# Seven block products for eight in part of an up-projection, with weight sums made by GpSimd

### What is the reference?

```python
for l in range(DEPTH):                      # DEPTH = 2
    ...
    x = x + jnp.concatenate([y_a, y_b, y_c], axis=-1) @ w_out[l]
    h = rmsnorm(x, ffn_norm[l])
    u = h @ ffn_w_up[l]                     # 1024 -> 2 * 2816
    a, bv = u[..., :D_FF], u[..., D_FF:]
    a = causal_dwconv(a, ffn_conv_w[l], ffn_conv_b[l])   # 3 taps
    x = x + (jax.nn.silu(a) * bv) @ ffn_w_down[l]
```

### What was edited?

In 8 of the 22 pairs of each layer (f = 5, 7, ..., 19, all in slot 1) the pair is computed as a 2x2 by 2x2 block product with seven block products in place of eight. The rows of the result are the two halves of the pair, its columns are two halves of the tokens (256 each), and the inner dimension of 1024 is split into two of 512. Each block product is 4 blocks of k times 3 matmuls of 128x256. It needs three sums of weight blocks for each such pair and a fourth that is written over a block of w_raw, made by four GpSimd additions of 128x512, and four sums of token blocks, made once a layer by VectorE during pairs 0 to 3. VectorE joins the seven products. Further, the hidden tiles are kept as float32 and split into high and low parts behind the up-projection's fast pairs, and the scaling of the second half by the norm's factor moves behind the down-projection.

```diff
+FAST_FROM, FAST_TO = 5, 19
+FAST = (FAST_TO - FAST_FROM) // 2 + 1
...
-        hid_hi, hid_lo = at("hid_hi", 0, [P, KF, S], F32R), at("hid_lo", 44, [P, KF, S], F32R)
+        hid = at("hid", 0, [P, KF, S])
+        hid_hi, hid_lo = at("hid_hi", 44, [P, KF, S], F32R), at("hid_lo", 0, [P, KF, S], F32R)
+        y_blk = at("y_blk", 44, [P, 768])
+        sums, u2 = at("sums", 40, [P, 3, 256]), at("u2", 43, [P, 256])
+        s_raw, s_lo, s_hi = at("s_raw", 44, [P, 3, 4, P]), at("s_lo", 44, [P, 3, 4, P], F32R), at("s_hi", 50, [P, 3, 4, P], F32R)
+        t_hi = at("t_hi", 56, [P, 4, 4, 256], F32R)
+        t_raw, t_lo = at("t_raw", 72, [P, 4, 4, 256]), at("t_lo", 72, [P, 4, 4, 256], F32R)
-        gain_sq = rms_f
+        gain_sq = at("gain_sq", 88, [P, S])
...
+                for n in range(FAST):
+                    f = FAST_FROM - 2 + 2 * n
+                    if n == 0:
+                        pool.wait_ge(sem("t_sum"), upto(pool, "t_sum", 16))
+                    pool.wait_ge(sem("tile_done"), upto(pool, "tile_done", T_UP + 2 * f + 2))
+                    pool.wait_ge(sem("w_loaded1"), upto(pool, "w_loaded1", 16 * (sum(n_dma[1::2][:C_UP // 2]) + f + 3)))
+                    pool.tensor_tensor(s_raw[:, 0], raw1[:, 0:4, 0:P], raw1[:, 4:8, 0:P], ALU.add).then_inc(sem("s_sum"), 1)
+                    pool.wait_ge(sem("s_sum"), upto(pool, "s_sum", 4 * n + 1))
+                    pool.tensor_tensor(raw1[:, 0:4, 0:P], raw1[:, 0:4, 0:P], raw1[:, 0:4, P:2 * P], ALU.add).then_inc(sem("s_sum"), 1)
+                    pool.tensor_tensor(s_raw[:, 1], s_raw[:, 0], raw1[:, 0:4, P:2 * P], ALU.add).then_inc(sem("s_sum"), 1)
+                    pool.wait_ge(sem("s_sum"), upto(pool, "s_sum", 4 * n + 3))
+                    pool.tensor_tensor(s_raw[:, 2], s_raw[:, 1], raw1[:, 4:8, P:2 * P], ALU.add).then_inc(sem("s_sum"), 1)
...
+                def fast_pair(i, n):
+                    f = 2 * i + 1
+                    t = T_UP + 2 * f
+                    own = (slice(256, 512), slice(0, 256))
+                    wh, wl = slot_view(w_hi, 1, KD), slot_view(w_lo, 1, KD)
+                    block = lambda k0, row: lambda k: (wh[:, k0 + k, row * P:row * P + P], wl[:, k0 + k, row * P:row * P + P])
+                    summed = lambda j: lambda k: (s_hi[:, j, k, :], s_lo[:, j, k, :])
+                    tokens_ = lambda k0, c: lambda k: (h_hi[:, k0 + k, own[c]], h_lo[:, k0 + k, own[c]])
+                    mixed_t = lambda j: lambda k: (t_hi[:, j, k, :], t_lo[:, j, k, :])
+                    part = lambda bank, c: ps[:, bank, c * 256:c * 256 + 256]
+                    split_ready(C_UP + f)
+                    pe.wait_ge(sem("tile_copied"), upto(pe, "tile_copied", t - 2))
+                    product(pe, part(5, 0), block(0, 1), tokens_(0, 0), range(4)).then_inc(sem("p1_done"), 1)
+                    product(pe, part(2, 1), block(4, 1), tokens_(4, 0), range(4))
+                    pe.wait_ge(sem("t_split"), upto(pe, "t_split", 4))
+                    product(pe, part(4, 0), block(0, 0), mixed_t(2), range(4))
+                    product(pe, part(4, 1), block(4, 0), mixed_t(3), range(4))
+                    pe.wait_ge(sem("s_split"), upto(pe, "s_split", n + 1))
+                    product(pe, part(3, 0), summed(1), mixed_t(1), range(4))
+                    product(pe, part(3, 1), summed(0), mixed_t(0), range(4)).then_inc(sem("tile_done"), 1)
+                    product(pe, part(2, 0), summed(2), tokens_(4, 1), range(4)).then_inc(sem("tile_done"), 1)
...
+                with pe.Fori(0, FAST) as n:
+                    i = n + FAST_FROM // 2
+                    for half in range(2):
+                        up_tile(i, 0, half)
+                    fast_pair(i, n)
...
-                            pe.wait_ge(sem("hid_lo"), upto(pe, "hid_lo", 8 * part + K))
-                            for half in range(2):
...
+                            wh, wl = slot_view(w_hi, j % 2, K), slot_view(w_lo, j % 2, K)
+                            if part == 0:
+                                pe.wait_ge(sem("tile_copied"), upto(pe, "tile_copied", T_DOWN + 4 * i + 2 * q - 2))
+                            for k in range(K):
+                                pe.wait_ge(sem("hid_lo"), upto(pe, "hid_lo", 8 * part + k + 1))
+                                for half in range(2):
+                                    dst, c = ps[:, 2 * q + half, :], slice(half * P, half * P + P)
+                                    h = 8 * part + k
+                                    pe.matmul(dst, wh[:, k, c], hid_hi[:, h, :], start=h == 0, stop=False)
+                                    pe.matmul(dst, wh[:, k, c], hid_lo[:, h, :], start=False, stop=False)
+                                    ins = pe.matmul(dst, wl[:, k, c], hid_hi[:, h, :], start=False, stop=h == KF - 1)
+                                    if k == K - 1:
+                                        ins.then_inc(sem("tile_done"), tick("tile_done"))
...
-                        act.activation(conv[:], conv[:], ACT.Silu).then_inc(sem("silu"), 1)
-                        act.wait_ge(sem("silu"), upto(act, "silu", f + 1))
-                        act.wait_ge(sem("tile_done"), upto(act, "tile_done", t + 2))
-                        high(C_UP + f + 2, s, KD, sum(dmas[s][:C_UP // 2]) + 2 * (i + 2))
-                        act.wait_ge(sem("tile_copied"), upto(act, "tile_copied", t + 2))
-                        act.activation(hid_hi[:, bass.ds(f, 1), :].rearrange("p a n -> p (a n)"), b_sb[:], ACT.Copy).then_inc(sem("hid_hi"), 1)
-                        act.wait_ge(sem("hid_hi"), upto(act, "hid_hi", f + 1))
...
+                def up_high(f, slot):
+                    act.wait_ge(sem("tile_done"), upto(act, "tile_done", T_UP + 2 * f + 2))
+                    high(C_UP + f + 2, slot, KD, sum(dmas[slot][:C_UP // 2]) + f - slot + 4)
+                def sums_high(f, n):
+                    act.wait_ge(sem("s_sum"), upto(act, "s_sum", 4 * n + 4))
+                    up_high(f, 1)
+                    act.activation(s_hi[:], s_raw[:], ACT.Copy).then_inc(sem("s_high"), 1)
+                def block_copies(j):
+                    act.wait_ge(sem("t_sum"), upto(act, "t_sum", 4 * j))
+                    act.activation(y_blk[:, 0:512], x_t[:, j], ACT.Copy, scale=col(G_FFN + j, 1))
+                    act.activation(y_blk[:, 512:768], x_t[:, 4 + j, 256:512], ACT.Copy, scale=col(G_FFN + 4 + j, 1)).then_inc(
+                        sem("y_blk"), tick("y_blk"))
+                def block_high(j):
+                    act.wait_ge(sem("t_sum"), upto(act, "t_sum", 4 * j + 4))
+                    act.activation(t_hi[:, :, j, :], t_raw[:, :, j, :], ACT.Copy).then_inc(sem("t_high"), tick("t_high"))
+                def hid_high(k):
+                    act.wait_ge(sem("tile_copied"), upto(act, "tile_copied", T_UP + 2 * k + 2))
+                    act.activation(hid_hi[:, k], hid[:, k], ACT.Copy).then_inc(sem("hid_hi"), 1)
+                for f in range(FAST_FROM - 1):
+                    conv_start(f, f % 2)
+                    block_copies(f)
+                    conv_silu(f)
+                    if f + 2 < FAST_FROM:
+                        up_high(f, f % 2)
+                    else:
+                        sums_high(f, 0)
+                    block_high(f)
+                def fast_act(n):
+                    f = 2 * n + FAST_FROM - 1
+                    conv_start(f, 0)
+                    act.wait_ge(sem("p1_done"), upto(act, "p1_done", n + 1))
+                    act.activation(sums[:, 2], ps[:, 5, 0:256], ACT.Copy).then_inc(sem("p1_kept"), 1)
+                    up_high(f, 0)
+                    conv_silu(f)
+                    conv_start(f + 1, 1)
+                    conv_silu(f + 1)
+                with act.Fori(0, FAST - 1) as n:
+                    fast_act(n)
+                    sums_high(2 * n + FAST_FROM, n + 1)
+                fast_act(FAST - 1)
+                up_high(FAST_TO, 1)
+                for f in (FAST_TO + 1, FAST_TO + 2):
+                    conv_start(f, f % 2)
+                    conv_silu(f)
+                    up_high(f, f % 2)
+                    for k in range(8 * (f - FAST_TO - 1), 8 * (f - FAST_TO)):
+                        hid_high(k)
+                for k in range(16, KF):
+                    hid_high(k)
...
-                        dve.wait_ge(sem("silu"), upto(dve, "silu", f + 1))
-                        dve.tensor_tensor(conv[:], conv[:], rms_f[:], ALU.mult).then_inc(sem("silu_scaled"), 1)
-                        dve.tensor_tensor(b_sb[:], ps[:, 2 * s + 1, :], conv[:], ALU.mult).then_inc(sem("tile_copied"), 1)
-                        dve.wait_ge(sem("tile_copied"), upto(dve, "tile_copied", t + 2))
-                        split_low(C_UP + f + 2, s, KD)
-                        dve.wait_ge(sem("hid_hi"), upto(dve, "hid_hi", f + 1))
-                        dve.tensor_tensor(hid_lo[:, bass.ds(f, 1), :].rearrange("p a n -> p (a n)"), b_sb[:],
```

(164 more changed lines are left out.)

### What did one profiled run look like?

One profiled execution on the slowest core, in us unless ns is written; L12 is line 12 of the kernel. 1 busy time (PEld: TensorE's weight loads), 2 busy tenths in 40 slices (PEclk: granted clock), 3 DMA queues, 4 the chain that ended last, 5 costly groups with the idle time before them and its releaser, 6 DMA issues.

```text
span 2002.6 us, 29029 instructions
## 1 busy us (share of the span) xinstructions
PE 1966.5 (98%) x10962; PEld 1613.9 (81%) x10962; DVE 1150.6 (57%) x1382; ACT 826.2 (41%) x1211; POOL 25.9 (1%) x52
## 2 busy tenths in 40 slices
PE   7999999999999999999999999999999999999998
PEld 5897788888887897788888888987777766798888
DVE  6866765655445866766555445846664633443435
ACT  5445443333223345443333222334445555554444
POOL 2001000000000001000000000000000000000000
PEclk8999999999999999999999999999999999999999
DMA  6213133332224223133332223523332212232222
GB/s 192 75 47 105 43 105 105 84 105 85 94 95 120 69 55 106 43 105 96 93 104 85 95 95 80 183 73 99 89 110 68 63 53 64 84 115 76 92 87 85
DMA packets 239916, 181.26 MB, mean 91 GB/s; under 512 B 12842, under 2 KB 232232, under 8 KB 239422
## 3 DMA queue, kind: packets, MB, share of 16 engines
q1 hardware_dynamic: 237856, 177.37, 29.6%
q0 software_dynamic: 1520, 1.17, 0.3%
q10 hardware_dynamic: 430, 1.23, 0.3%
HBM read 168.21 MB, written 2.10 MB: 85 GB/s over the span
## 4 chain that ended last, share of the span: by engine, by line
PE 88%; DVE 6%; issue 2%; ACT 2%; DMA 1%; SPq 0%; DVEq 0%; ACTq 0%
PE ps L863 24%; PE ps L865 23%; PE ps L864 23%; PE ps L626 2%; PE ps L650 2%; PE ps L639 2%; DVE amat L2087 2%; PE ps L1285 1%; PE ps L1286 1%; PE ps L1287 1%; PE ps L506 1%; PE ps L475 1%; DMA w_raw<-in_w_in_dram 1%; PE ps L1169 1%; PE ps L495 1%
## 5 line engine op out<-in xcount | busy, mean ns | idle before, releaser
L863 PE MATMUL ps<-h_hi,w_hi 128*128 128x512 f32 x1376 | 553.8, 402 | 2.3 <-ACT qk L1557 2.0
L865 PE MATMUL ps<-h_hi,w_lo 128*128 128x512 f32 x1376 | 541.0, 393 | 0.0
L864 PE MATMUL ps<-h_lo,w_hi 128*128 128x512 f32 x1376 | 537.1, 390 | 0.0
L1973 DVE TENSOR_TENSOR w_lo<-w_raw,w_hi 128x2048 fp32r<-128x2048 f32 (+3 forms) x110 | 227.2, 2065 | 225.5 <-ACT w_hi L1564 218.0
L863 PEld LDWEIGHTS ps<-h_hi,w_hi 128*128 128x128 f32 x1376 | 259.4, 189 | 61.0 <-issue 7.4
L865 PEld LDWEIGHTS ps<-h_hi,w_lo 128*128 128x128 f32 x1376 | 259.2, 188 | 59.6
L864 PEld LDWEIGHTS ps<-h_lo,w_hi 128*128 128x128 f32 x1376 | 259.5, 189 | 56.0 <-issue 1.9
L1564 ACT ACTIVATE w_hi<-w_raw 128x2048 fp32r<-128x2048 f32 (+3 forms) x108 | 186.8, 1729 | 232.4 <-PE ps L865 211.9
L2362 DVE TENSOR_TENSOR w_lo<-w_raw,w_hi 128x1024 fp32r<-128x1024 f32 (+1 forms) x118 | 126.5, 1113 | 167.4 <-ACT w_hi L1816 166.7
L863 PE MATMUL ps<-w_hi,h_hi 128*128 128x256 f32 x544 | 152.4, 280 | 0.3 <-DVE h_lo L837 0.2
L864 PE MATMUL ps<-w_lo,h_hi 128*128 128x256 f32 x544 | 150.7, 277 | 0.0
(11 more groups left out here) (390 smaller groups left out, 2767.6 us busy)
## 6 DMA issues: line engine op xcount, KB each, us to landing
w_raw<-in_ffn_w_up_dram SPq DMA_DIRECT2D x88, 512.0 KB, 4.6
w_raw<-in_w_in_dram SPq DMA_DIRECT2D x41, 1024.0 KB, 5.3
w_raw<-in_w_in_dram SPq DMA_DIRECT2D x32, 512.0 KB, 5.2
w_raw<-in_ffn_w_down_dram SPq DMA_DIRECT2D x32, 512.0 KB, 4.0
w_raw<-in_w_out_dram SPq DMA_DIRECT2D x12, 1024.0 KB, 5.6
w_raw<-in_ffn_w_down_dram SPq DMA_DIRECT2D x16, 384.0 KB, 3.4
swapped<-qk SPq DMA_DIRECT2D x96, 64.0 KB, 2.0
w_raw<-in_w_mem_kv_dram SPq DMA_DIRECT2D x4, 1024.0 KB, 5.8
```

The lines of the kernel that those rows point to most:

```text
L863: pe.matmul(dst, lh, rh, start=first and j == 0, stop=False)
L864: pe.matmul(dst, lh, rl, start=False, stop=False)
L865: ins = pe.matmul(dst, ll, rh, start=False, stop=last and j == len(order) - 1)
L1973: dve.tensor_tensor(w_lo[:, slot, 0:n], w_raw[:, slot, 0:n], w_hi[:, slot, 0:n].bitcast(F32), ALU.subtract).then_inc(sem("w_split"), 1)
```

### How long did it take before?

| | |
|---|---|
| median of 3 runs | 2002.53 us (2002.37 to 2003.14) |
| profiled execution, its time | 2004.78 us |
| profiled execution, its span | 2002.6 us |
| TensorE busy | 1966.5 us (98% of the span) |
| VectorE busy | 1150.6 us (57%) |
| ScalarE busy | 826.2 us (41%) |
| GpSimd busy | 25.9 us (1%) |
| share of TensorE in the chain that ended last | 88% |
| mean granted TensorE clock | 0.995 of full speed |

### What happened to the run time?

The edit cost 1.5% of the run time.

The changed kernel took 2032.75 us (median of 4 runs, 2031.24 to 2035.4) against 2002.57 us, a ratio of 1.0147 (95% interval 1.0135 to 1.0159): 30 us slower.

A forecast was written before the change was run, and what follows sets the result against it. TensorE was taken to set the pace in the up-projection, with a serial weight chain beside it. 2002.5 - 21.9 (fast pairs) + 8 (chain) + 18 (entry) + 1.4 (scaling) = 2008 us, range 1994 to 2025.

The forecast's parts named there:

- 0.6 us lost per fast pair: Up-projection: serial chain of four GpSimd additions, w_hi and w_lo, about 10.4 us against 10.95, costs 14 fast pairs 8 us.
- The rival: Fast pairs: GpSimd and two-input VectorE instructions exclude each other, losing 1.5 to 2 us each, about 2024 us; chance one in three.
- the gain: Up-projection: sixteen fast pairs of 84 x 0.114 = 9.6 us instead of 10.95 save 1.37 us each, 21.9 us.
- the moved scaling: End of each layer: the extra scaling adds 1.4 us in all.
- Entry: Before a layer's first fast pair: token sums make VectorE late, then a serial chain; 9 us TensorE idle a layer, 18 us.

### Why was the prediction wrong?

The direction was right, the size wasn't: it forecast 2008 us in a range of 1994 to 2025, and the kernel took 2032.75. The main cause of the slowdown is contention between GpSimd and VectorE: while GpSimd adds weights, VectorE's scaling and taps of the same pair take 4.79 us in place of 2.34, and TensorE waits for what follows them. With GpSimd busy for nearly as long in the same place but only writing zeros (so that the weight sums are left out), the kernel took 2010.7 us, 22 us less, although its wait before the first fast pair of a layer was 0.4 us longer. With the additions on VectorE and nothing left out it took 2011.7 us, 21 us less, of which 4.9 us are a shorter chain before the first fast pairs. So some 19 to 22 of the 30 us are the price of contention, 19 being the waits before the fast pairs alone (14 x 1.35). A fast pair is one of the eight a layer with seven block products; a plain pair is any other.

- **The step that failed: 0.6 us lost per fast pair.** The forecast summed GpSimd (5.6 us), w_hi and w_lo to 10.4 us, said that VectorE's joins, taps and SiLU end 6.4 us after the fast pair, and concluded that the chain just fits or misses by a little. The durations were nearly right: GpSimd took 5.95 us, and with writes of 5.7 us everything fitted without a wait. What was missing is that the scaling grew from 0.69 to 1.29 us and the two taps from 1.65 to 3.50 us, 2.45 us more in front of SiLU and w_hi. SiLU then ended 7.4 us after the fast pair, later than the sums, where with GpSimd's writes it ended 5.0 us after it and ahead of them. From the last matmul of the plain pair to the first of the fast pair it became 1.58 us instead of 0.23, and the fast pair itself took 10.06 us instead of 9.76 in the kernel with writes: 1.65 us each, 14 times, 23 us where 8 were put. Of the 1.65 the 0.30 are not shown to be contention: with the additions on VectorE a fast pair took 10.06 us too.
- **The rival had it.** The prediction named turns between the two engines as a mechanism with one chance in three, 1.5 to 2 us a fast pair and 2024 us. The Trainium skill, SBUF — State Buffer, section Who interferes with whom, states that a VectorE instruction with two SBUF inputs and a GpSimd one that reads SBUF exclude each other, that a VectorE instruction with at most one SBUF input is not touched outside its two-port modes, and that a GpSimd instruction which only writes doesn't disturb those with two inputs. The traces agree on all three: 0.75 against 1.80 and 1.55 us for the taps, 0.69 us for the join with a PSUM operand, 0.69 us for the scaling beside GpSimd's writes. Had each waited for the whole of the other, the scaling would have taken 1.43 us and the first tap 2.00, worked out from the starts and lengths in the trace; measured were 1.29 and 1.80, a little less than whole turns, with lengths on GpSimd that the profile gives only roughly. The chance was put too low, and the rival's 2024 us fell short as well, since the gain and the moved scaling below were off in it too.
- **Entry came out right in size, with a part that was not foreseen.** Entry is the step into the first fast pair of a layer. Forecast: 9 us of TensorE idle a layer, because the token sums make VectorE late in pairs 0 to 3, at 13 us a pair. Measured: VectorE took 12.34 us a pair there, TensorE lost 6.5 us of idle time and then 2.3 us at half clock, 8.8 us; the low clock was no term of the forecast, so that the sum met 9 is in part luck. With the token sums left out the kernel took 2015.9 us, 16.9 us less, and the idle time was gone.
- **The gain was put too high.** 21.9 us rested on 0.114 us a narrow matmul (256 columns), close to the commonest pace before, 0.1133. In the fast pairs the products with weight sums ran at 0.120. A fast pair takes 9.76 us at best, so 16 of them gain 16 x 1.23 = 19.7 us; with the 0.30 us above counted here and not there, 16 x 0.93 = 14.9 us.
- **The moved scaling was put too low**, at 1.4 us for both layers. The down-projection with the products behind it grew from 131.80 to 133.85 us in layer 0, 2.05 us, as TensorE waited three times for w_lo. Then VectorE reached layer 1 late: TensorE waited 2.0 us for it and went to 1.2 GHz, so that 641.48 to 656.67 us before (15.19 us) became 653.38 to 673.97 us (20.59 us), 5.4 us more. All six changed kernels have these waits (1.4 to 2.0 us for the last one). In the one with neither weight sums nor token sums the clock stayed at full speed and that stretch took 17.12 us. So about 1.9 of the 5.4 us are the wait and the rest is clock. No kernel had the scaling back in its old place, or the later splitting of the hidden tiles, so which of the two makes VectorE late is not shown.

Layer 0's up-projection before ran from 262.58 to 505.16 us, after from 261.57 to 515.00: 10.85 us more. That is 6.54 at entry, 1.35 for the first fast pair at low clock (12.34 - 10.99), and 7 x (1.35 - 0.93) = 2.94 for the others. Twice 10.85, twice 2.05 and 5.4 make 31.2 us; the span grew by 28.5, as the stretches ahead of layer 0's up-projection and behind that of layer 1 were 1.0 and 1.7 us shorter.

### What carries over to other kernels?

Before work moves to GpSimd, list what VectorE does at that very moment: if it reads two operands from SBUF while GpSimd reads there too, both engines slow down, and the slowed instruction of VectorE can hold back the very step that waits for GpSimd. An idle engine's time isn't free, and a busy engine's idle slots may be the better place: VectorE, busy for 62% of the span, took the additions over and the kernel was 21 us faster. Where a fraction of the matmuls is saved, price each wait added on TensorE with the slow clock that may follow it.

### What did the runs show of the hardware?

- A GpSimd addition of 128x512 float32 took 1.29 us, and 1.62 us where it began while VectorE was in an instruction with two SBUF operands; where it had begun first, it kept its 1.29 us and the VectorE instruction was stretched. VectorE's own addition of the same size took 0.69 us. Sixteen-column GpSimd writes came every 0.05 us.
- Narrow matmuls were slower behind a gap on TensorE: behind gaps of 0.40 and 1.58 us the first 48 of a fast pair took 5.75 us at full clock, without a gap mostly 5.44 us. The first fast pair of the run without token sums took 5.65 us without a gap, so the gap isn't the whole of it; the cause wasn't tried.
- Behind 6.4 us of idle time the granted clock was 0.5 for about 5 us; behind 2.0 us, which followed a stretch of short matmuls and waits, it was 0.5 as well. In the kernel with neither weight sums nor token sums it stayed at 1.0 behind a wait of 1.86 us at that same place, where it fell to 0.5 behind waits of 1.4 to 1.7 us in four others, so the length of the wait alone did not decide. Behind the waits of 1.2 us it stayed at 1.0.
